# Layer norm statistics two groups deep, stores of the moved caches in two parts, expert rows turned earlier, and x1 tiles loaded ahead of the final sum

**Profile.** How to read it: one execution, slowest core, us unless ns; L and a number is a source line. 1 busy time by engine, 2 the same in 40 slices (tenths; PEclk the granted TensorE clock), 3 DMA queues, 4 the chain that set the end, 5 groups by cost and what they waited for, 6 DMA issues and landing times.

```text
span 2722.1 us, 38182 instructions; the slowest of 8 cores (2556.6 to 2722.1 us)
## 1 busy us (share of the span) xinstructions
PE 1721.6 (63%) x12056; PEld 1093.7 (40%) x12056; DVE 1307.6 (48%) x2295; ACT 846.1 (31%) x1345; POOL 492.4 (18%) x584
## 2 busy tenths in 40 slices
PE   2778886753224225743999994477777777777710
PEld 1435554323223222421444463355555555555510
DVE  2665552259999503446444456443334333333433
ACT  1434442123223223622222223133333333333400
POOL 1322221000000002300000010233333333333200
PEclk9999997876555557866999996688888888888865
DMA  7668757567777776571544296288878788888568
GB/s 141 160 121 152 152 140 149 102 175 269 249 246 262 268 248 136 127 134 46 132 114 112 88 325 194 76 270 267 259 251 267 261 275 265 268 255 262 164 225 285
DMA packets 161914, 536.91 MB, mean 197 GB/s; under 512 B 45377, under 2 KB 61889, under 8 KB 144073
## 3 DMA queue, kind: packets, MB, share of 16 engines
q1 hardware_dynamic: 99305, 388.60, 44.5%
q10 hardware_dynamic: 6000, 85.00, 12.2%
q0 software_dynamic: 56416, 60.88, 11.7%
HBM read 578.99 MB, written 216.66 MB: 292 GB/s over the span
## 4 chain that ended last, share of the span: by engine, by line
PE 46%; DMA 24%; DVE 9%; issue 6%; another core or an unknown queue 6%; ACT 5%; POOL 2%; SPq 1%; DVEq 0%; ACTq 0%; POOLq 0%
DMA arena<-cache_k 10%; PE psum L2420 7%; PE psum L2424 6%; PE psum L2396 6%; PE psum L1901 6%; DMA kws<-arena 6%; PE psum L1908 3%; DMA arena<-yks 2%; PE psum L1988 2%; PE psum L945 2%; PE psum L2372 2%; DMA arena<-q_norm_g 1%; DMA y<-arena 1%; PE psum L2016 1%
## 5 line engine op out<-in xcount | busy, mean ns | idle before, releaser
L1419 DVE SCALAR_TENSOR_TENSOR arena<-arena 128x2048 f32<-128x2048 f32 (+1 forms) x240 | 316.3, 1318 | 26.5 <-DVE arena L1419 1.8
L2420 PE MATMUL psum<-arena 128*128 128x256 bf16 x1536 | 226.6, 295 | 144.3 <-ACT arena L2441 96.3
L1577 PE MATMUL psum<-arena 96*128 96x96 f32 (+1 forms) x512 | 100.9, 359 | 298.8 <-DMA arena<-cache_k 292.7
L2424 PE MATMUL psum<-arena 128*128 128x256 bf16 x1536 | 240.8, 298 | 57.7 <-issue 57.5
L2531 DVE TENSOR_TENSOR arena<-psum,arena 128x256 bf16<-128x256 f32 x192 | 81.5, 425 | 378.4 <-ACT arena L2457 192.6
L2420 PEld LDWEIGHTS psum<-arena 128*128 128x128 bf16 x1536 | 154.8, 104 | 198.0 <-issue 162.7
L2396 PE MATMUL psum<-arena 128*128 128x512 bf16 x768 | 202.9, 421 | 7.5 <-ACT arena L2478 6.3
L1577 PEld LDWEIGHTS psum<-arena 96*128 96x128 f32 (+1 forms) x512 | 78.0, 195 | 319.8 <-issue 317.4
L2424 PEld LDWEIGHTS psum<-arena 128*128 128x128 bf16 x1536 | 161.4, 106 | 101.2 <-issue 70.3
L2457 ACT ACTIVATE arena<-psum 128x256 f32<-128x256 f32 x192 | 73.5, 383 | 413.2 <-PE psum L2424 188.8
L1901 PE MATMUL psum<-arena 128*128 128x512 bf16 (+1 forms) x960 | 192.0, 344 | 8.8 <-ACT arena L1454 8.6
(11 more groups left out here) (332 smaller groups left out, 2887.3 us busy)
## 6 DMA issues: line engine op xcount, KB each, us to landing
arena<-w_eg SPq DMA_DIRECT2D x128, 512.0 KB, 3.9
arena<-w_eu SPq DMA_DIRECT2D x128, 512.0 KB, 4.4
arena<-w_ed SPq DMA_DIRECT2D x128, 512.0 KB, 4.1
kws<-cache_k ACTq DMA_DIRECT2D x16, 2304.0 KB, 13.5
vws<-cache_v ACTq DMA_DIRECT2D x16, 2304.0 KB, 14.4
arena<-xin SPq DMA_DIRECT2D x32, 512.0 KB, 6.0
arena<-cache_k SPq DMA_DIRECT2D x16, 1024.0 KB, 17.4
arena<-cache_v SPq DMA_DIRECT2D x16, 1024.0 KB, 15.1
```

Source lines behind the costliest of these rows:

```text
L1419: e.scalar_tensor_tensor(out=dst, in0=src, scalar=convw[:, j, i:i + 1], in1=dst, op0=ALU.mult, op1=ALU.add).then_inc(dve_done.sem, 1)
L1577: ins = e.transpose(out=bank(2 + i % 2)[:, h * 128:h * 128 + rows], in_=kv32[j // 4][0:rows, j % 4, h * 128:(h + 1) * 128], identity=ident ...
L2420: ins = e.matmul(out=bk[:, 0:CAP], lhsT=wg_[:, k, c * 128:(c + 1) * 128], rhs=xT[s % 2][:, k, :], start=(k == 0), stop=(k == 7))
L2424: ins = e.matmul(out=bk[:, CAP:2 * CAP], lhsT=wu_[:, k, c * 128:(c + 1) * 128], rhs=xT[s % 2][:, k, :], start=(k == 0), stop=(k == 7))
```

**Timings so far.**

| what | value |
|---|---|
| measured time, median of 3 | 2753.37 us (2737.84 to 2758.92) |
| profiled execution | 2724.32 us |
| its span, slowest core | 2722.1 us |
| spans of the 8 cores | 2556.6 to 2722.1 us |
| busy TensorE / VectorE / ScalarE / GpSimd | 1721.6 / 1307.6 / 846.1 / 492.4 us |
| moved by DMA on that core | 536.91 MB |

**Computes.**

```python
def layer_norm(x, g, b):
    mu = mean(x); xc = x - mu
    return xc * rsqrt(mean(xc * xc) + EPS) * g + b
...
h = rms_norm(x, norm_mix_g)
z_q, z_k, z_v, z_conv, z_mq, z_gate = split(h @ w_in)
q = rope_partial(rms_norm(z_q), pos); k = rope_partial(rms_norm(z_k), pos)
A = dilated window attention (3 head groups, 4 query heads each) @ w_attn_proj
u = a * sigmoid(b)                       # a, b = split(z_conv)
c = depthwise causal conv of width 31 over u, + conv_b
C = silu(layer_norm(c)) @ w_conv_proj
M = attention of rms_norm(z_mq) into 256 memory tokens @ w_mem_proj
x1 = x + (sigmoid(g_a)*A + sigmoid(g_c)*C + sigmoid(g_m)*M) @ w_out
h2 = rms_norm(x1, norm_ffn_g)
# router: top group of 4, in it the top 2 of 8 experts, gates w
for e in range(32):
    hid = silu(h2 @ w_expert_gate[e]) * (h2 @ w_expert_up[e])
    y += gates[:, e] * (hid @ w_expert_down[e])
y = x1 + y
# also returned: the sample group's caches moved on by 4 rows
kws = concat(cache_k, k)[:, 4:]; vws = concat(cache_v, v)[:, 4:]
```

**Patch.**

- Attention: ScalarE's copy of the query projection out of PSUM is gone. VectorE scales straight from PSUM, and the next projection waits until it has.
- Gated linear unit: the memory keys and values are projected after blocks 9 and 13 instead of 2 and 5.
- Layer norm: statistics of a group are taken while the group before is scaled, in eight PSUM banks; the inverse root is ScalarE's Ln and Exp instead of three Newton steps on VectorE.
- Sample stage: the stores of 95 partitions become one of 15 and one of 80.
- Memory attention: one reciprocal on VectorE instead of Ln and Exp on ScalarE.
- Experts: the next unit's rows are turned after the first block, ahead of the down products, and evacuated there; one signal for gate and up together; an overflow weight is gathered by one instruction instead of two.
- Final sum: ten x1 tiles are loaded as soon as staging buffers fall free at the end of the experts; the expert results have three slots of their own, and a slot waits for the sum instead of the store.

```diff
             else:
-                e.wait_ge(act_done.sem, at["q out", c - 1])
+                e.wait_ge(dve_done.sem, at["q scale", c - 1])
...
-            e.activation(out=qf[c % 2][0:rows, 0:nt].rearrange("p t g d -> p t (g d)"), in_=bank(0, nt).rearrange("p (t x) -> p t x", t=nt)[0:rows, :, 0:384],
-                         func=AF.Copy).then_inc(act_done.sem, 1)
-            at.mark(act_done, "q out", c)
...
             h, tiles, slot, c0 = ITEMS[c]
             nt, rows = len(tiles), TT[tiles[0]][1]
             e.wait_ge(pool_done.sem, at["q rstd", c])
-            e.wait_ge(act_done.sem, at["q out", c])
+            if c >= 2:
+                e.wait_ge(act_done.sem, at["qb", c - 2])
+                e.wait_ge(dve_done.sem, at["q turn", c - 2])
             for i in range(nt):
                 for g in range(3):
-                    ins = e.scalar_tensor_tensor(out=qf[c % 2][0:rows, i, g, :], in0=qf[c % 2][0:rows, i, g, :],
+                    ins = e.scalar_tensor_tensor(out=qf[c % 2][0:rows, i, g, :], in0=bank(i)[0:rows, g * 128:(g + 1) * 128],
                                                  scalar=qss[c % 2][0:rows, i * 3 + g:i * 3 + g + 1], in1=gq[0:rows, :], op0=ALU.mult, op1=ALU.mult)
             ins.then_inc(dve_done.sem, 1)
             at.mark(dve_done, "q scale", c)
...
-        MEM_AT = {2: 0, 5: 1, 9: 2}
+        MEM_AT = {9: 0, 13: 1, 17: 2}
...
+            e.wait_ge(dve_done.sem, at["mkT", 1])
...
         def pe_ln(e):
             e.wait_ge(dve_done.sem, at["conv", 3])
-            e.wait_ge(act_done.sem, at["PTs", 15])
             for gi, (t0, n) in enumerate(TG):
-                if gi > 0:
-                    e.wait_ge(dve_done.sem, at["ln mean", gi - 1])
+                b = (gi % 4) * 2
+                if gi >= 4:
+                    e.wait_ge(dve_done.sem, at["ln var", gi - 4])
                 for j in range(4):
-                    ins = e.matmul(out=bank(0)[:, 0:n], lhsT=ones_f, rhs=cP[:, j, t0:t0 + n], start=(j == 0), stop=(j == 3))
+                    ins = e.matmul(out=bank(b)[:, 0:n], lhsT=ones_f, rhs=cP[:, j, t0:t0 + n], start=(j == 0), stop=(j == 3))
                 ins.then_inc(pe_done.sem, 1)
                 at.mark(pe_done, "ln sum", gi)
-                if gi > 0:
-                    e.wait_ge(dve_done.sem, at["ln var", gi - 1])
                 for j in range(4):
                     e.wait_ge(act_done.sem, at["ln sq", gi, j])
-                    e.matmul(out=bank(1)[:, 0:n], lhsT=ones_f, rhs=sqc[j % 2][:, 0:n], start=(j == 0), stop=(j == 3)).then_inc(pe_done.sem, 1)
+                    e.matmul(out=bank(b + 1)[:, 0:n], lhsT=ones_f, rhs=sqc[j][:, 0:n], start=(j == 0), stop=(j == 3)).then_inc(pe_done.sem, 1)
                     at.mark(pe_done, "ln sumsq", gi, j)
+
+        def act_ln_sq(e, gi):
+            if gi >= len(TG):
+                return
+            t0, n = TG[gi]
+            for j in range(4):
+                if gi > 0:
+                    e.wait_ge(pe_done.sem, at["ln sumsq", gi - 1, j])
+                e.activation(out=sqc[j][:, 0:n], in_=cP[:, j, t0:t0 + n], func=AF.Square).then_inc(act_done.sem, 1)
+                at.mark(act_done, "ln sq", gi, j)
         def act_ln(e):
             e.wait_ge(dve_done.sem, at["conv", 3])
+            act_ln_sq(e, 0)
+            act_ln_sq(e, 1)
...
-                    at.mark(act_done, "ln sq", gi, j)
+                r = rstd[gi % 2][:, 0:n]
+                e.wait_ge(dve_done.sem, at["ln veps", gi])
+                e.activation(out=r, in_=r, func=AF.Ln).then_inc(act_done.sem, 1)
+                at.mark(act_done, "ln log", gi)
+                e.wait_ge(act_done.sem, at["ln log", gi])
+                e.activation(out=r, in_=r, func=AF.Exp, scale=-0.5).then_inc(act_done.sem, 1)
+                at.mark(act_done, "ln rstd", gi)
+                act_ln_sq(e, gi + 2)
                 for j in range(4):
                     e.wait_ge(dve_done.sem, at["ln scaled", gi, j])
-                    e.activation(out=cT[:, j, t0:t0 + n], in_=tln[j % 2][:, 0:n], func=AF.Silu,
+                    e.activation(out=cT[:, j, t0:t0 + n], in_=tln[j][:, 0:n], func=AF.Silu,
                                  scale=lng[:, j:j + 1], bias=lnb[:, j:j + 1]).then_inc(act_done.sem, 1)
                     at.mark(act_done, "cT", gi, j)
+        def dve_ln_stats(e, gi):
+            if gi >= len(TG):
+                return
+            t0, n = TG[gi]
+            b = (gi % 4) * 2
+            mn, r, sq = mean[gi % 2][:, 0:n], rstd[gi % 2][:, 0:n], msq[:, 0:n]
+            e.wait_ge(pe_done.sem, at["ln sum", gi])
+            if gi >= 2:
+                e.wait_ge(dve_done.sem, at["ln scaled", gi - 2, 3])
+            e.tensor_scalar(out=mn, in0=bank(b)[:, 0:n], scalar1=1.0 / 512, scalar2=None, op0=ALU.mult).then_inc(dve_done.sem, 1)
+            at.mark(dve_done, "ln mean", gi)
+            e.wait_ge(dve_done.sem, at["ln mean", gi])
+            e.tensor_tensor(out=sq, in0=mn, in1=mn, op=ALU.mult).then_inc(dve_done.sem, 1)
+            at.mark(dve_done, "ln msq", gi)
+            e.wait_ge(pe_done.sem, at["ln sumsq", gi, 3])
+            e.wait_ge(dve_done.sem, at["ln msq", gi])
+            e.scalar_tensor_tensor(out=r, in0=bank(b + 1)[:, 0:n], scalar=1.0 / 512, in1=sq, op0=ALU.mult, op1=ALU.subtract).then_inc(dve_done.sem, 1)
+            at.mark(dve_done, "ln var", gi)
+            e.wait_ge(dve_done.sem, at["ln var", gi])
+            e.tensor_scalar(out=r, in0=r, scalar1=0.0, scalar2=EPS, op0=ALU.max, op1=ALU.add).then_inc(dve_done.sem, 1)
+            at.mark(dve_done, "ln veps", gi)
+
         def dve_ln(e):
+            dve_ln_stats(e, 0)
...
-                for it in range(3):
-                    e.wait_ge(dve_done.sem, at["ln y", gi, it])
-                    e.tensor_tensor(out=nwt[:, 0:n], in0=msq[:, 0:n], in1=msq[:, 0:n], op=ALU.mult).then_inc(dve_done.sem, 1)
-                    at.mark(dve_done, "ln yy", gi, it)
-                    e.wait_ge(dve_done.sem, at["ln yy", gi, it])
-                    e.tensor_tensor(out=nwt[:, 0:n], in0=nwt[:, 0:n], in1=var[:, 0:n], op=ALU.mult).then_inc(dve_done.sem, 1)
-                    at.mark(dve_done, "ln vyy", gi, it)
-                    e.wait_ge(dve_done.sem, at["ln vyy", gi, it])
-                    e.tensor_scalar(out=nwt[:, 0:n], in0=nwt[:, 0:n], scalar1=-0.5, scalar2=1.5, op0=ALU.mult, op1=ALU.add).then_inc(dve_done.sem, 1)
-                    at.mark(dve_done, "ln step", gi, it)
-                    e.wait_ge(dve_done.sem, at["ln step", gi, it])
-                    e.tensor_tensor(out=msq[:, 0:n], in0=msq[:, 0:n], in1=nwt[:, 0:n], op=ALU.mult).then_inc(dve_done.sem, 1)
-                    at.mark(dve_done, "ln y", gi, it + 1)
...
+                dve_ln_stats(e, gi + 1)
                 for j in range(4):
-                    tl = tln[j % 2]
-                    if (gi, j) >= (0, 2):
-                        gp, jp = (gi, j - 2) if j >= 2 else (gi - 1, j + 2)
-                        e.wait_ge(act_done.sem, at["cT", gp, jp])
-                    e.tensor_tensor(out=tl[:, 0:n], in0=cP[:, j, t0:t0 + n], in1=mean[:, 0:n], op=ALU.subtract).then_inc(dve_done.sem, 1)
+                    tl = tln[j][:, 0:n]
+                    if gi > 0:
+                        e.wait_ge(act_done.sem, at["cT", gi - 1, j])
+                    e.tensor_tensor(out=tl, in0=cP[:, j, t0:t0 + n], in1=mean[gi % 2][:, 0:n], op=ALU.subtract).then_inc(dve_done.sem, 1)
                     at.mark(dve_done, "ln centred", gi, j)
+                    if j == 0:
+                        e.wait_ge(act_done.sem, at["ln rstd", gi])
                     e.wait_ge(dve_done.sem, at["ln centred", gi, j])
-                    e.tensor_tensor(out=tl[:, 0:n], in0=tl[:, 0:n], in1=var[:, 0:n], op=ALU.mult).then_inc(dve_done.sem, 1)
+                    e.tensor_tensor(out=tl, in0=tl, in1=rstd[gi % 2][:, 0:n], op=ALU.mult).then_inc(dve_done.sem, 1)
                     at.mark(dve_done, "ln scaled", gi, j)
...
                     else:
-                        e.dma_start(out=dst[12:1532].rearrange("(p r) h d -> p r (h d)", r=16)[:, 0:4, :], in_=kv32[i][1:96]).then_inc(kv_out[i].sem, 16)
+                        e.dma_start(out=dst[12:252].rearrange("(p r) h d -> p r (h d)", r=16)[:, 0:4, :], in_=kv32[i][1:16]).then_inc(kv_out[i].sem, 16)
+                        at.mark(kv_out[i])
+                        e.dma_start(out=dst[252:1532].rearrange("(p r) h d -> p r (h d)", r=16)[:, 0:4, :], in_=kv32[i][16:96]).then_inc(kv_out[i].sem, 16)
                     at.mark(kv_out[i], "kv out", i, b)
...
                         at.mark(act_done, "mem P", i, m)
-                i = it - 7
-                if 0 <= i < UM:
-                    e.wait_ge(pe_done.sem, at["mem d", i])
-                    if i > 0:
-                        e.wait_ge(dve_done.sem, at["moT", i - 1])
-                    e.activation(out=rden, in_=bank(6), func=AF.Ln).then_inc(act_done.sem, 1)
-                    at.mark(act_done, "mem ln", i)
```

(118 more changed lines are left out.)

30 lines of the change are left out of this document (1 added, 29 removed).

**After the run.** Faster: a run takes 6.2% less time than it did.

| | before | after |
|---|---|---|
| median | 2745.61 us (4 runs) | 2592.07 us (4 runs) |
| runs | 2727.66 to 2758.92 us | 2573.24, 2575.88, 2608.26, 2666.46 us |
| profiled execution, span of the slowest core | 2724.32 us, 2722.1 us | 2573.24 us, 2571.4 us |
| spans of the 8 cores | 2556.6 to 2722.1 us | 2545.6 to 2571.4 us |

The ratio of after to before is 0.9381, with a 95% interval of 0.9279 to 0.9483. The two longer runs of after are left out of what follows, as are one of 2553.87 us in experiment 3 and one of 2714.86 us in experiment 4: in all four one die's granted clock was low throughout (2608.26: 0.795 to 0.803; 2666.46: 0.757 to 0.768), which is seen with the kernel before as well and is not what is explained here.

A forecast was written before the change was run, and what follows sets the result against it. The prediction took a chain through the changed places one after another, so savings add: 60 + 60 + 75 + 22 + 10 - 15 = 212 us off 2753 gives about 2541 us, range 2445 to 2645.

The forecast's parts named there:

- experts save 75 us: Experts: rows turned a block earlier end TensorE's 144 us idle, half returning as other waits; shorter gaps help the clock.
- attention loses 10 us: Attention: a projection now waits for VectorE's scaling, about 0.3 us for each of 34 items, 10 us lost.
- strongest case for a slower kernel: Split stores useless, experts bound by landing weights, attention 3 us an item, reciprocal 60 us: about 2790 us.
- the wide reciprocal loses 5 us: Memory attention: the wide reciprocal on VectorE may lose 5 us.
- Layer norm, 60 us forecast: Layer norm: 12 of 27 VectorE instructions a group left, groups overlap; stage from 114.8 to 55 us, saving 60.
- Sample stage, 60 us forecast: Sample stage: splitting badly spread 95-partition stores frees some 4 us in each of 16 rounds; taken as 60 us.
- Linear unit, 10 us forecast: Linear unit: it loses its wait of 11 us, saving 10 us.
- final sum, 22 forecast: Final sum: ten of 17 x1 tiles, 5 MB, leave it and it waits less for stores, saving 22 us.

The follow-up runs named there:

- experiment 3: The changed kernel with only the attention part put back (ScalarE copies the query projection out of PSUM): 2464.10, 2466.83 and 2468.24 us.
- experiment 4: The changed kernel with the sample stage's store of 95 partitions in one piece again: 2626.17, 2627.66 and 2630.49 us.

**Why the prediction was right, and where its steps were not.**

The kernel was forecast at 2541 us, with a range of 2445 to 2645, and took 2592.07 us in the median, 2573.24 and 2575.88 us in its two shorter runs. The forecast gain of 212 us was the sum of terms over the stages; the measured gain of about 154 to 171 us has a different make-up.

**The main cause of the measured gain is the expert stage on one die:** turning the next unit's rows earlier and gathering each overflow weight at once ended its long cores. With only the expert part of the change the kernel took 2574.65 us, the same as the whole change. With everything changed but that part it took 2720.8 us. In the kernel before, cores 4 and 5 of the profile needed 836 and 860 us for the experts and six cores 692 to 744; after, all eight need 698 to 710. The metric is the slowest core, so that closing this gap counts in full.

**What makes the long cores is two things together, on a die that is disturbed by a third that stays open.** One is that the next unit's rows were turned and evacuated late, just ahead of the unit that reads them. The other is the number of gathers that GpSimd issues for overflow weights. Late turn alone cost 60 us (2635.35 us), two gathers for each weight instead of one cost 32 us (2607.37 us), both together 145 us (2720.8 us), 53 more than the two costs added. With the late turn, one gather for each weight and separate signals, two of four runs stood at the same level as with joined signals (2633.75 us against 2635.35), and two had no long core (2559.01 and 2562.40 us). With the late turn kept and the weight gathers cut from 96 to 6 there were no long cores either (2565.84 us, experts 686 to 706 us); this run loaded the weights of one overflow unit only and so read 94 MB less. That the number of gathers counts, and not only their bytes, rests on the 32 us, where the same 579 MB were read.

The waits of TensorE from 1780 to 2380 us say more. All rows are the changed kernel with its expert part varied, the second with signals joined and the first and last with signals apart. In each row are the four cores of the disturbed die, or for the changed kernel itself (early, 48) all eight; a pause is one for which the profile shows no releaser:

| turn | weight gathers | pauses, us | waits for evacuated rows, us | experts, us |
|---|---|---|---|---|
| late | 96 | 19 to 53 | 88 to 117 | 833 to 860 |
| late | 48 | 19 to 33 | 83 to 95 | 742 to 774 |
| early | 96 | 65 to 92 | 0 | 710 to 759 |
| early | 48 | 0 to 31 | 0 | 698 to 710 |
| late | 6 | 16 to 36 | 55 to 65 | 702 to 706 |

The early turn takes away the wait for evacuated rows and not the pauses. The last row has both, on cores that are not long: up to some 90 us in 600, about what a core of the other die waits there for ScalarE instead. So the weight gathers alone do not make the disturbance. Nor is its cost the sum of these waits alone. In the third row the longest core waited 98 us in all, little more than the 86 to 92 us of the other die, but it did 3628 products in that window against 3947 to 4006, at a granted clock of 0.90 against 0.93 to 0.94. In the last row the clock was 0.97 to 0.98, and nothing was lost.

How it looks in the trace of the kernel before, TensorE's waits from 1780 to 2380 us, first on core 5, then on core 0:

```profile
PE psum L2420 <- ACT arena L2441: 65.9, 18, 4.6
PE psum L2424 <- issue: 40.0, 51, 2.1
PE psum L2420 <- DVE arena L2444: 35.4, 15, 5.4
```

```profile
PE psum L2396 <- ACT arena L2478: 92.3, 33, 5.0
...
PE psum L2420 <- DVE arena L2444: 2.7, 3, 1.4
```

On core 5 TensorE stops inside the up products that follow the transposes ("issue", no releaser in the profile), the evacuations L2441 and L2444 come late, and the next unit's first product L2420 waits for them, over 100 us in this window. On core 0 the same wait is 2.7 us, and TensorE waits instead for ScalarE's scaling of the down products (L2478), which stands behind a cast that waits for weights: that core is bound by transfers, at a DMA share of 0.99 to 1.01 in slices of 100 us. The early turn puts two more blocks of gate and up products and the down products of the unit before between the turn and the next unit. Not all of the long stage is waiting: of the 159 us between the windows of the experts on core 5 and core 0 (864 and 705 us), some 60 are TensorE's busy time (654.06 us in 4608 records against 587.79 in 4544), at granted clocks of 0.88 and 0.94. No run separates that clock from the waits. What pauses TensorE, how GpSimd's gathers lengthen the waits, and why on one die only, is not shown by any run.

**Step "experts save 75 us": the turn was named rightly, the size was not, and the gathers were missing.** The wait for evacuated rows, 144 us, was read from the slowest core, and half of it was expected to come back as other waits. The stage gave 162 us there (860 to 698) and next to nothing on core 0 (704 to 703), which was at the transfer bound already. Transfers did take over, at a share of 0.96 instead of 0.78, but only at 312 GB/s instead of 247, so that less came back than was assumed. The forecast put nothing on the number of gathers, and did not ask why only some cores waited.

**Step "attention loses 10 us" failed.** It grew by 90 to 99 us over the cores (321 to 411 on core 5), and with the old way put back the kernel took 2464 to 2468 us, the fastest of all. The PSUM banks of a query projection are now held until VectorE has scaled from them. So the steps of an item run one after another. The chain of the changed kernel, core 5, shows one item from projection to projection (L1035 squares, L1103 sums, L1082 and L1085 take the root, L1117 scales):

```profile
307.01 4.14 PE psum L948 x16
...
311.29 0.82 ACT arena L1035
...
312.27 0.96 DVE arena L1103
...
313.39 0.25 POOL arena L1082
...
313.78 1.36 POOL arena L1085
...
315.37 1.65 DVE arena L1117 x6
```

These 9.2 us and the handovers between them make 10.25 us to the next projection at 317.26. The prediction priced only the wait of the projection itself, at 0.3 us for each item, and not the loop it closes; its strongest case for a slower kernel was near with 3 us an item (90 us over 34 items are 2.6). What was saved, ScalarE's copy of 0.8 us, had stood beside that path. The granted clock fell as well, from 0.92 to 0.84 in the stage, while TensorE went from busy 239.18 of 274 us to busy 266.00 of 370, and the projection's mean rose from 344 to 408 ns at full tile size.

**Step "the wide reciprocal loses 5 us" failed.** One takes 3349 ns, against 609 and 629 ns for the Ln and Exp that it replaces, and it stands in VectorE's stream ahead of the scaling of the next queries. Sixteen of them make 53.6 us, VectorE's busy time in the stage rose from 45.79 to 97.69 us, and the stage grew from 85 to 126 us; no run put the reciprocal back alone. The trace before had a reciprocal of 16 elements at 258 ns only, too narrow to show the cost of an element. The Trainium skill, "VectorE: DVE Perf Modes", section "First, the fixed hardware budget", says that Reciprocal is an iterative divide with a repeat count of 8; the measured 3349 ns against 692 ns for a product of the same width agree in kind. These are the windows of the stage on core 5, before and after (VectorE is the third engine):

```profile
1049.00:1134.00 85.00, 62.19 (x325) 27.46 (x326) 45.79 (x118) 45.89 (x83) 27.39 (x43) 0.96 0.46 115
```

```profile
1071.00:1197.00 126.00, 73.56 (x316) 28.72 (x317) 97.69 (x134) 27.73 (x51) 25.52 (x40) 0.81 0.33 77
```

**Layer norm, 60 us forecast, 59 measured** (114 to 55 us). VectorE's busy time fell from 71.2 to 33.1 us as counted from 12 of 27 instructions, and ScalarE became the fullest engine with 40.7 of 55.2 us, since from the second group on it loads a table before each group's Ln (1.28 us), and another before each group's Silu.

**Sample stage, 60 us forecast, 53 to 70 measured.** It is shorter by 53 us on core 5 and by 69 on core 0, and the kernel with the store in one piece took 2626 to 2630 us, 53 more. The DMA share was 0.74 with one store and 0.98 with two. The Trainium skill, "DMA: Bandwidth & Descriptors", section "Why a DMA increments its semaphore by 16 and not by 1", says that a DMA uses the largest number of engines up to 16 that divides the slowest dimension of both its sides. By that rule 95 partitions take 5 engines, 15 take 15 and 80 take 16; the shares agree with it, though no row here counts the engines.

**Linear unit, 10 us forecast, 14 measured; final sum, 22 forecast, 23 measured on core 5** (98 to 84 us and 123 to 100 us). For the layer norm, the linear unit and the final sum no run put the part back alone; these are differences of stages.

So the total came into the range by luck in part: on core 5 a gain underrated by 87 us stands against two losses underrated by 80 and 36 us. On cores 0 to 3, which were not long in the profile before, the change is worth 11 us on average (from 20 and 27 us on cores 0 and 3 to nothing on cores 1 and 2).

The strongest case for a slower kernel was added up wrongly: 34 items of 3 us and 60 us for the reciprocal, less 60 for the layer norm and 22 for the final sum, come to 2833 us on 2753, not to 2790.

**What to carry to other kernels.**

Look at all cores before pricing a stage: where the slowest core takes 860 us and its neighbours 700 for the same program, the gap is the first thing to win, and the neighbours show the bound that is reached. A copy out of PSUM that looks useless can be what lets the next product start; before it is dropped, add up the whole loop that then closes through the banks, not the one wait. When several changes come together, run each stage's part alone: here one part carried the whole gain, and one other, left out, gave another 107 us.

**What was not expected of the hardware.**

- The same program had long cores on one die only, in 19 of 21 runs of the kernel before, on cores 0 to 3 on two chips and on cores 4 to 7 on a third. The level was steady: 2711.57 to 2726.95 us over 5 runs of the kernel with the old expert part.
- With a late turn and 96 weight gathers, the expert loop was 130 to 165 us longer on one die without its transfers being the limit: a long core moved 265 GB/s at a DMA share of 0.83, one of the other die 319 GB/s at 1.00.
- With only 6 weight gathers the same die still showed TensorE's pauses without a releaser, 16 to 36 us in 600, and waits for evacuated rows of 55 to 65 us, where the other die showed neither.
- A reciprocal of 128x512 float32 from PSUM took 3349 ns, 4.8 times a product of the same width (692 ns).
